# Moving the key and value projections, the gating input and half of a depthwise convolution in a two-layer hybrid decoder

## The diff under test

- For panels 1, 2, 3, 5, 6 and 7 the keys and values (12 of the 16 steps of `inb`) are projected and evicted earlier: those of panel i+2 in steps 12 to 23 of the down projection of window i, those of panel 1 in the attention of panel 0. Only the four query steps stay in `inout`.
- For panels 2, 3, 5, 6 and 7 the projection of the gating unit's input (`ina` 8 and 9, `gu`) comes behind the output projection, the mixing result is taken up behind the normalisation of panel i+1, and the gating unit's norm goes into the up projection.
- From panel 2 on, the second group of channels of the convolution goes to GpSimd, two instructions for each tap (product into `ct`, sum into `acc`), but for its first tap. VectorE keeps the first group, 24 of its taps in `inout`.
- Banks of PSUM for projections in the time of an attention come from the three that it doesn't use.
- At the start TensorE waits for the first constants only; layer vectors and the other constants load behind the input. The constants for means become plain ones, and the scale goes into ScalarE's `Ln`.

```diff
+INB_ORDER = [list(range(16)) for i in range(8)]
+AHEAD = (1, 2, 3, 5, 6, 7)
+for _i in AHEAD:
+    INB_ORDER[_i] = list(range(4, 16)) + list(range(4))
+INB_POS = [{g: n + 1 for n, g in enumerate(o)} for o in INB_ORDER]
+N_SEC = 24
+K_SPLIT = 2
...
+    def sec_steps(a, n):
+
+        for t in range(n):
+            k = sec.get(a, 0)
+            sec[a] = k + 1
+            if a < K_SPLIT:
+                add("cv", a, k)
+            else:
+                add("cv", a, 2 * k, 0)
+                add("cv", a, 2 * k + 1, 0)
+                add("cv", a, k, 1)
...
-            for t in range(3):
-                add("cv", a, t)
+            sec_steps(a, 3)
...
+        late = a in AHEAD and a >= 2
         if a is not None:
-            add("ina", a, 8)
-            add("gu", a, 0)
-            add("ina", a, 9)
-            add("gu", a, 1)
+            if not late:
+                add("ina", a, 8)
+                add("gu", a, 0)
+                add("ina", a, 9)
+                add("gu", a, 1)
             add("sgr", a)
...
         if a is not None:
+            if late:
+                add("ina", a, 8)
+                add("gu", a, 0)
+                add("ina", a, 9)
+                add("gu", a, 1)
             add("mx", a, 0)
             add("mx", a, 1)
-            add("mt", a, 0)
-            add("mt", a, 1)
-            add("inb", a, 0)
-            add("inb", a, 1)
+            if not late:
+                add("mt", a, 0)
+                add("mt", a, 1)
+                add("inb", a, 0)
+                add("inb", a, 1)
+            ks = INB_ORDER[a][2:] if a not in AHEAD else [2, 3]
...
         if a is not None:
+            if late:
+                add("inb", a, 0)
+                add("inb", a, 1)
+                add("mt", a, 0)
+                add("mt", a, 1)
             add("ev", a, 0)
             add("ev", a, 1)
             add("sgq", a, 0)
             add("sgq", a, 1)
-            for k in range(2, 16):
+            for k in ks:
...
+            if a in AHEAD:
+                sec_steps(a, 6)
...
+        done_0 = N_SEC if a is not None and a >= K_SPLIT else 12
...
+        if a is not None and a >= K_SPLIT and not early:
+            k_up = 25
+        k0_in = done_0
+        k0_up = 31 if early else k_up if a is not None and a < K_SPLIT else N_SEC
         for u in range(44):
             add("up", i, u)
+            if u == 2 and i + 1 in AHEAD and i >= 1:
+                add("sgm", a)
+                add("sgx", a)
+                add("sgs", a, 0)
+                add("sgs", a, 1)
             todo = []
             while a is not None and done_k < 31 and 12 + (k_up - 12) * (u + 1) // (37 if early else 44) > done_k:
-                todo += [("cv", a, done_k, 0), ("cv", a, done_k, 1)]
+                add("cv", a, done_k, 1)
                 done_k += 1
+            while a is not None and done_0 < k0_up and k0_in + (k0_up - k0_in) * (u + 1) // (37 if early else 44) > done_0:
+                todo.append(("cv", a, done_0, 0))
+                done_0 += 1
...
+            if x in AHEAD and 12 <= n < 24:
+                add("inb", x, n - 8)
+                add("ev", x, n - 8)
...
-        if n < 8:
-            add("n1q", 1, n)
-        elif n == 8:
+        if n < 4:
+            add("n1q", 1, 2 * n)
+            add("n1q", 1, 2 * n + 1)
+        elif n == 4:
             add("n1m", 1)
             add("n1r", 1)
-        elif n < 17:
-            add("n1s", 1, n - 9)
+            for m in range(8):
+                add("n1s", 1, m)
+        elif n >= 6:
+            add("inb", 1, n - 2)
+            add("ev", 1, n - 2)
...
-        _c = min(range(8) if _s[0] in _free_run else (5, 6, 7), key=lambda b: (_age[b], b))
+        _c = min(range(8) if _s[0] in _free_run and not _open else (5, 6, 7), key=lambda b: (_age[b], b))
...
+                elif k == "cv" and i >= K_SPLIT and s[3] == 1 and s[2] > 0:
+                    t = s[2]
+                    e.wait_ge(sm["cg"], 31 * i + t)
+                    e.tensor_scalar_mul(out=ct[:, :], in0=hc[:, 1, t:t + 512],
+                                        scalar1=pvc(i, PV_CW + 31 + t)).then_inc(sm["cx"], 1)
+                    e.wait_ge(sm["cx"], 30 * (i - K_SPLIT) + t)
+                    e.tensor_tensor(out=acc[:, 1, :], in0=acc[:, 1, :], in1=ct[:, :], op=ALU.add).then_inc(sm["cg"], 1)
...
-            e.wait_ge(sm["cst"], 48)
+            e.wait_ge(sm["cst"], 16)
...
-                    e.activation(out=r1[:, :], in_=ps[:, b, :], func=AF.Ln, bias=eps[:, :]).then_inc(sm["l1"], 1)
+                    e.activation(out=r1[:, :], in_=ps[:, b, :], func=AF.Ln, scale=1 / 1024, bias=eps[:, :]).then_inc(sm["l1"], 1)
...
-                        else:
-                            e.wait_ge(sm["cv"], max(62 * i + 2 * t + c - 1, 0))
+                        elif c == 0 or i < K_SPLIT:
+                            e.wait_ge(done, 31 * i + t)
                             e.scalar_tensor_tensor(out=acc[:, c, :], in0=hc[:, c, t:t + 512],
                                                    scalar=pvc(i, PV_CW + 31 * c + t), in1=acc[:, c, :],
-                                                   op0=ALU.mult, op1=ALU.add).then_inc(sm["cv"], 1)
+                                                   op0=ALU.mult, op1=ALU.add).then_inc(done, 1)
```

More of the change, by code:

```diff
@@ L133, in inout @@
                 if a is not None and m in (5, 6, 7):
-                    add("cv", a, m - 2)
+                    sec_steps(a, 1)
             add("n2q", o, 7)
@@ L168, in inout @@
                 if o is not None and 8 <= k < 14:
-                    add("cv", a, k - 2)
+                    sec_steps(a, 1)
+            if a in AHEAD:
+                sec_steps(a, 6)
     def chain(i):
@@ L229, in window @@
             while a is not None and done_k < 31 and k_up + (31 - k_up) * (n + 1) // 13 > done_k:
-                todo += [("cv", a, done_k, 0), ("cv", a, done_k, 1)]
+                add("cv", a, done_k, 1)
                 done_k += 1
+            while a is not None and done_0 < 31 and k0_up + (31 - k0_up) * (n + 1) // 13 > done_0:
+                todo.append(("cv", a, done_0, 0))
+                done_0 += 1
             if x is not None and 4 <= n < 12:
@@ L394 @@
 _last = [None] * 8
+_open = False
 _free_run = {"ina", "inb", "out", "mx", "sgm", "n2m", "setup"}
@@ L398 @@
         _i, _k = _s[1], _s[2]
+        _open = _k <= NSLOT[_i]
         if _k < NSLOT[_i]:
@@ L529, in _ @@
                     e.dma_start(out=cb[:, :], in_=cb_d).then_inc(sm["cst"], 16)
[L530 to L533, removed]
+            for l in range(L):
+                e.dma_start(out=pvt[l][:, :], in_=pv_d[l]).then_inc(sm["pv"], 16)
+            e.dma_start(out=ch[:, :], in_=ch_d).then_inc(sm["cs2"], 16)
+            e.dma_start(out=ones32[:, :], in_=cf_d[:, 0:128]).then_inc(sm["cs2"], 16)
             e.dma_start(out=trm[:, :], in_=cf_d[:, 128:256]).then_inc(sm["mk"], 16)
@@ L712, in _ @@
                         e.wait_ge(sm["s1"], 8 * i + m + 1)
-                        ins = e.matmul(ps[:, b, :], lhsT=on1024, rhs=hT1[:, m, :], start=m == 0, stop=m == 7)
+                        ins = e.matmul(ps[:, b, :], lhsT=ones, rhs=hT1[:, m, :], start=m == 0, stop=m == 7)
                     ins.then_inc(sm["m1"], 1)
@@ L737, in _ @@
                     free(s)
+                    if INB_POS[i][g] == 1:
+                        e.wait_ge(sm["h1"], 8 * i + 8)
                     if g < 8:
@@ L765, in _ @@
                         e.wait_ge(sm["sq"], 2 * i + c + 1)
-                        ins = e.matmul(ps[:, b, :], lhsT=on256, rhs=yT[:, 2 + c, :], start=c == 0, stop=c == 1)
+                        ins = e.matmul(ps[:, b, :], lhsT=ones, rhs=yT[:, 2 + c, :], start=c == 0, stop=c == 1)
                     ins.then_inc(sm["ms"], 1)
@@ L816, in _ @@
                         e.wait_ge(sm["aq"], 4 * i + p + 1)
-                        ins = e.matmul(ps[:, b, :], lhsT=on512, rhs=yT[:, 4 + p, :], start=p == 0, stop=p == 3)
+                        ins = e.matmul(ps[:, b, :], lhsT=ones, rhs=yT[:, 4 + p, :], start=p == 0, stop=p == 3)
                     ins.then_inc(sm["ma"], 1)
@@ L821, in _ @@
                     free(s)
-                    e.wait_ge(sm["cv"], 62 * i + 62)
+                    e.wait_ge(sm["cv"], 31 * i + 31)
+                    e.wait_ge(sm["cg"], 31 * i + 31)
                     for c in range(2):
@@ L830, in _ @@
                     for c in range(2):
-                        ins = e.matmul(ps[:, b, :], lhsT=on256, rhs=yT[:, c, :], start=c == 0, stop=c == 1)
+                        ins = e.matmul(ps[:, b, :], lhsT=ones, rhs=yT[:, c, :], start=c == 0, stop=c == 1)
                     ins.then_inc(sm["mv"], 1)
@@ L858, in _ @@
                         e.wait_ge(sm["s2"], 8 * i + m + 1)
-                        ins = e.matmul(ps[:, b, :], lhsT=on1024, rhs=hT2[:, m, :], start=m == 0, stop=m == 7)
+                        ins = e.matmul(ps[:, b, :], lhsT=ones, rhs=hT2[:, m, :], start=m == 0, stop=m == 7)
```

(9 more changed lines are left out.)

46 lines of the change are left out of this document (23 added, 23 removed).

## The program it belongs to

```python
p = rmsnorm(x, g_mix[l]) @ w_in[l]
a_val, a_gate, b_u, b_v, c_q, c_k, c_v = jnp.split(p, splits, axis=-1)
h = a_val * jax.nn.sigmoid(a_gate)
h = causal_dwconv(h, conv_w, conv_b)                # 31 taps, 256 channels
y_a = jax.nn.silu(layernorm(h, ln_g, ln_b))
u = jax.nn.gelu(b_u, approximate=False)
vv = layernorm(jax.nn.gelu(b_v, approximate=False), g, b)
y_b = u * (causal 128x128 position mixing of vv per head + b_s)
y_c = stick_breaking_attention(c_q, c_k, c_v)       # 8 heads of 64, causal
y = jnp.concatenate([_rms(y_a), _rms(y_b), _rms(y_c)], axis=-1) * g_out[l]
x = x + y @ w_out[l]
up = causal_dwconv(rmsnorm(x, g_ffn[l]) @ w_up[l], ffn_conv_w[l], ffn_conv_b[l])   # width 3
gate, val = jnp.split(up, 2, axis=-1)
x = x + (jax.nn.silu(gate) * val) @ w_down[l]       # inner width 2816
```

## Where the time went without the edit

| | before |
|---|---|
| time of the profiled execution | 2378.37 us |
| its span on the slowest core | 2376.8 us (cores 2356.4 to 2376.8) |
| TensorE busy | 2021.1 us (85%) |
| VectorE busy | 1573.8 us (66%) |
| ScalarE busy | 1526.9 us (64%) |
| GpSimd busy | 472.2 us (20%) |
| one tap of the convolution on VectorE, mean | 800 ns (480 of them, 365.2 us) |
| one gate-times-value product on GpSimd, 128x1024 | 2381 ns (88 of them) |

### Profiler output for the unedited kernel

The page is one execution under the profiler, slowest core; times in us unless marked ns, Lnnn a source line. Parts: engine busy times, 40 slices in busy tenths (PEclk is TensorE's granted clock), DMA queues, the critical chain, the costliest instruction groups (busy, mean ns, idle before and its releaser), DMA issues.

```text
span 2376.8 us, 37695 instructions; the slowest of 8 cores (2356.4 to 2376.8 us)
## 1 busy us (share of the span) xinstructions
PE 2021.1 (85%) x9560; PEld 814.6 (34%) x9560; DVE 1573.8 (66%) x2422; ACT 1526.9 (64%) x2189; POOL 472.2 (20%) x497
## 2 busy tenths in 40 slices
PE   2769878988789988799888988899778998889898
PEld 1325332443224422234433533334222342223343
DVE  1757776588644878555886677758875487754583
ACT  1454775557776688894445467665768659889351
POOL 0010341012310023300241022211231101221032
PEclk9769998999899988899999999999998999889899
DMA  8628987744456434366676533344222351112443
GB/s 199 153 54 181 222 170 165 211 124 125 99 138 177 146 98 116 84 165 190 158 168 164 182 107 98 101 139 170 89 68 86 102 195 65 59 37 68 142 142 116
DMA packets 107052, 313.24 MB, mean 132 GB/s; under 512 B 12320, under 2 KB 13344, under 8 KB 106272
## 3 DMA queue, kind: packets, MB, share of 16 engines
q1 hardware_dynamic: 95904, 261.54, 34.2%
q0 software_dynamic: 10944, 49.29, 13.8%
HBM read 318.64 MB, written 66.06 MB: 162 GB/s over the span
## 4 chain that ended last, share of the span: by engine, by line
PE 50%; ACT 20%; DVE 13%; issue 13%; DMA 2%; POOL 1%; ACTq 1%; DVEq 0%; SPq 0%; POOLq 0%
PE ps L870 13%; PE ps L883 8%; PE ps L741 5%; PE ps L851 5%; ACT e L1001 4%; ACT sp L1016 4%; PE ps L730 4%; ACT L900 3%; PE ps L799 3%; ACT f L1007 3%; DVE acc L1234 3%; PE ps L790 2%; DVE e L1202 2%; PE ps L778 2%; DVE f L1211 2%
## 5 line engine op out<-in xcount | busy, mean ns | idle before, releaser
L870 PE MATMUL ps<-hT,W 128*128 128x512 bf16 x2816 | 680.1, 396 | 99.7 <-DVE G L1279 70.6
L870 PEld LDWEIGHTS ps<-hT,W 128*128 128x128 bf16 x2816 | 270.4, 101 | 467.1 <-issue 200.1
L1001 ACT ACTIVATE e<-ps 128x1024 bf16<-128x1024 f32 (+2 forms) x320 | 285.4, 892 | 160.6 <-PE ps L783 83.1
L1016 ACT ACTIVATE sp<-e 128x1024 f16<-128x1024 bf16 (+2 forms) x320 | 297.2, 929 | 141.8 <-DVE e L1202 132.2
L1202 DVE TENSOR_SCALAR e<-e 128x1024 bf16<-128x1024 bf16 (+2 forms) x320 | 171.4, 536 | 297.3 <-ACT e L1001 296.9
L1234 DVE SCALAR_TENSOR_TENSOR acc<-hc,pv,acc 128x512 f32<-128x512 f32 x480 | 365.2, 800 | 0.1
L883 PE MATMUL ps<-actb,W 128*128 128x512 bf16 x1408 | 354.7, 395 | 0.9 <-POOL actb L646 0.9
L1007 ACT ACTIVATE f<-ps 128x1024 bf16<-128x1024 f32 (+2 forms) x320 | 286.1, 894 | 30.6 <-PE ps L799 28.7
L1211 DVE TENSOR_TENSOR f<-e,f 128x1024 bf16<-128x1024 bf16 (+2 forms) x320 | 216.2, 676 | 107.7 <-ACT f L1007 105.1
L646 POOL TENSOR_TENSOR actb<-G,V 128x1024 bf16<-128x1024 f32 x88 | 208.0, 2381 | 328.2 <-ACT G L1102 325.9
L799 PE MATMUL ps<-sp,chs 128*128 128x512 f16 (+3 forms) x640 | 183.3, 370 | 86.6 <-ACT sp L1016 85.4
(11 more groups left out here) (108 smaller groups left out, 2082.1 us busy)
## 6 DMA issues: line engine op xcount, KB each, us to landing
W<-wb SPq DMA_DIRECT2D x252, 512.0 KB, 3.7
W<-wb SPq DMA_DIRECT2D x112, 352.0 KB, 3.1
xr<-xs SPq DMA_DIRECT2D x96, 256.0 KB, 3.6
W<-w POOLq DMA_DIRECT2D x36, 512.0 KB, 10.0
xr<-x SPq DMA_DIRECT2D x72, 256.0 KB, 4.5
wb<-W SPq DMA_DIRECT2D x36, 512.0 KB, 9.8
wb<-w POOLq DMA_DIRECT2D x36, 512.0 KB, 7.2
xs<-X SPq DMA_DIRECT2D x32, 256.0 KB, 5.0
```

The lines of the kernel that those rows point to most:

```text
L870: ins = e.matmul(ps[:, b, :], lhsT=wt[:, 256 * kk + c:256 * kk + c + 128], rhs=hT2[:, kk, :], start=kk == 0, stop=kk == 7)
L1001: e.activation(out=ee[g % 3][:, :, c0:512], in_=ps[:, 0:2, c0:512], func=AF.Exp).then_inc(sm["e1"], 1)
L1016: e.activation(out=sp[g % 2][:, :, c0:512], in_=ee[g % 3][:, :, c0:512], func=AF.Ln, bias=1.0).then_inc(sm["ln"], 1)
```

## Timing with the edit

New time over old: 1.0556, so slower.

The changed kernel takes 2512.88 us (median of 5 runs, 2507.05 to 2515.72) against 2380.54 us before: the ratio is 1.0556, with a 95% interval of 1.0539 to 1.0573. It is 132 us slower.

A forecast was written before the change was run, and what follows sets the result against it. TensorE was taken to bound the kernel between windows, with no engine full in the up projection. Gains of 25 + 12 + 8 + 5 = 50 us, less some 5 for gaps, gave 2335 us, range 2275 to 2400 us.

The forecast's parts named there:

- The down projection grows by 9 us: Down projection: with about 9 us free and a 0.96 clock to win back, plus 12 ScalarE evictions, it grows 9 us.
- 14.3 us leave each time between windows: Between windows, bound by TensorE: moving keys (114.9/8) and values (57.2/8) out takes 14.3 us of TensorE away each time.
- The convolution is nearly even: Convolution taps on GpSimd: VectorE's relief and its stretched SBUF instructions nearly cancel, a gain of 5 us in all.
- The row behind the forecast's price: Evidence for VectorE stretching where GpSimd is busy: 14 taps took 17.75 us, 1.27 us each, beside the gate products.
- two instructions of 1140 ns: GpSimd taps: 30 taps of two instructions, each near a square's 1140 ns, add some 65 us of GpSimd per panel.
- expected the attention's products to be hit: Attention: GpSimd's stretching of VectorE's SBUF instructions would hit its products and the normalisations too; no separate size.
- allowed 5 us for it: In front of the up projection: few projection steps are left to cover the normalisation; gaps cost some 5 us.
- Panel 1's keys and values were to gain 12 us: Panel 1's keys and values go into an attention that fills TensorE little: a gain of 12 us.
- The start was to gain 8 us: Start: TensorE waited 33.9 us for the last of the constants; 8 us of that should go.
- The way to the other side: Attention chain: GpSimd holds up VectorE some 15 us a panel for six panels, giving about 2400 us; slower had 0.22.
- gains of 45 us: Whole kernel: the 50 us sum of gains, less some 5 us for gaps in front of the up projection.
- a gain of 25 us: Keys and values moved into the down projection: 5 us left for each of five panels, 25 us.

The follow-up runs named there:

- both parts undone: The changed kernel with all convolution taps back on VectorE and keys, values and gating input projected where they stood before: 2371.15 us, ratio 0.9961 to the kernel before.

## Afterwards

### Why the prediction was wrong

The main cause of the 132 us is the earlier projection of keys and values: with the gating unit's input behind the output projection it costs 74.3 us by itself (2445.5 us against 2371.2 with both parts undone). It makes the down projections 86 us longer and the up projections 51 us, and takes 56 us out of the start and the times between windows. The second cause is that GpSimd's taps slow down VectorE: half the taps on GpSimd cost 54.7 us by themselves (2425.8 us). Together the two cost 12.7 us more than their sum. The rest of the change gains a little: with both parts undone the kernel ran at 0.996 of before.

**"The down projection grows by 9 us": the first step that failed.** The forecast took about 9 us of idle TensorE and a clock of 0.96 as room for 14.3 us of keys and values. The 9 us came from a stretch whose start was 19 us late; by its matmuls the down projection of panel 1 is 110.6 us long with 94.2 us of TensorE, so 16.4 us were idle at a clock of 0.92. More room made no smaller growth. It was 19.2 us a window in the changed kernel (485.6 to 581.8 us for five) and 17.2 us with all taps on VectorE (491.1 to 576.9), on the slowest core; the medians over the eight cores give 17.0 and 17.6 us. Here are these five down projections, with both parts undone and then with only the taps back on VectorE; the columns are start:end, length, busy time of TensorE, its weight loads, VectorE, ScalarE and GpSimd, the mean granted clock of TensorE, and DMA.

```profile
344.00:441.20 97.20, 78.13 (x359) 28.32 (x358) 56.34 (x91) 63.13 (x75) 23.12 (x28) 0.93 0.66 155
...
1475.20:1567.00 91.80, 78.35 (x359) 28.34 (x358) 59.90 (x91) 62.92 (x75) 25.39 (x22) 0.94 0.31 97
...
sum 491.00, PE 413.31 PEld 146.43 DVE 275.11 ACT 347.11 POOL 112.02; mean PE 82.66 PEld 29.29 DVE 55.02 ACT 69.42 POOL 22.40
```

```profile
349.90:465.40 115.50, 95.24 (x455) 39.07 (x454) 55.61 (x91) 68.16 (x87) 23.18 (x27) 0.93 0.59 152
...
1514.80:1633.30 118.50, 97.70 (x455) 39.67 (x454) 59.54 (x91) 68.69 (x87) 25.73 (x22) 0.90 0.29 93
...
sum 576.90, PE 491.55 PEld 197.75 DVE 273.64 ACT 372.46 POOL 112.45; mean PE 98.31 PEld 39.55 DVE 54.73 ACT 74.49 POOL 22.49
```

TensorE was idle for 491.0 - 413.3 = 77.7 us of the five without the moved work and for 576.9 - 491.6 = 85.3 us with it: in sum there is no less idle time, although 78.2 us of busy time came in. In windows 1 and 5 it is that simple: TensorE is busy for 13.5 and 13.1 us more, and the stretches are 13.1 and 12.4 us longer. The idle time of such a stretch comes in short waits along the attention's chain: in window 0 of the kernel before, TensorE waited 9 times, 11.4 us in all, for a logarithm of ScalarE, and VectorE 12 times, 16.6 us, for an exponential. Work that TensorE's fixed order puts between two steps of that chain delays the next step and everything behind it; that is how I read the growth. The 14.3 us per window also became 15.6 us; the moved matmuls had run at a granted clock of 1.00 (2.4 GHz) between windows and now ran at a mean of 0.90 to 0.95, between that and 1.2 GHz. With seven of eight of these matmuls left out, and all evictions and loads kept, the time fell from 2445 to 2392 us and the five down projections by 54.1 us, 10.8 of the 12.5 us taken out of each. So some two thirds of the growth of 85.8 us go with the matmuls themselves. The last 31.8 us stay without them, 28.1 of it in windows 0, 3 and 4, and there the trace has waits of a new kind. The moved steps share three banks with the chain of the convolution's norm. In the changed kernel TensorE waits ahead of two value steps (L819) until ScalarE frees such a bank (L1106, L1120), and ahead of a third until it evicts a value tile (L1065). From the timeline of window 0:

```profile
420.15 1.34 PE L819 MATMUL ps<-W,hT 128*128 128x256 bf16 x8 [2.25 <-ACT r L1106]
...
436.71 1.03 PE L819 MATMUL ps<-W,hT 128*128 128x256 bf16 x8 [2.60 <-ACT v L1065]
...
444.44 0.87 PE L819 MATMUL ps<-W,hT 128*128 128x256 bf16 x4 [2.56 <-ACT r L1120]
```

The groups of the moved steps in the down projection of window 0 (349.9 to 465.4 us), with only the taps back on VectorE:

```profile
L819 PE MATMUL ps<-W,hT 128*128 128x256 bf16 x64 | 9.8, 304 | 7.4 <-ACT v L1065 2.6 <-ACT r L1120 2.6 <-ACT r L1106 2.3
L814 PE MATMUL ps<-hT,W 128*128 128x512 bf16 x32 | 8.3, 406 | 4.8 <-DVE acc L1318 3.0 <-DVE hT L1219 1.8
```

That is 12.3 us of idle TensorE ahead of the moved steps in window 0, and it is 6.5 us in window 3, 12.3 in window 4 and nothing in windows 1 and 5: 31.1 us in all, 24.4 of them for the emptying of a bank and 6.7 for the normalised input (L1219). With seven eighths of the matmuls left out these waits still sum to 31.4 us. In the same three windows TensorE's other idle time fell from 46.9 to 24.6 us. So gaps were filled there, but the waits of the moved steps took more than was won. No run gave these steps banks of their own, so what that would bring stays open.

**"14.3 us leave each time between windows": right for TensorE, but given back.** The forecast counted on 14.3 us for each of five panels. With the taps on VectorE, these five stretches fell by 55 us (52.0 to 39.8 us ahead of window 2), short of 71.5 us. But the up projections behind them grew by 51 us. Between windows VectorE is busy for 34 of 52 us, and its taps there had been free beside TensorE's work. With fewer matmuls to stand beside, work of VectorE slid into the up projection: six taps more in each of six (26 instead of 20 in window 0, 50 instead of 44 in window 1), and for five of them the norm of the gating unit. There VectorE is as loaded as TensorE (120.7 and 118.7 of 146.4 us in window 1 with both parts undone). The sums over the six up projections of windows 0, 1, 2, 4, 5 and 6, with both parts undone, then with only the taps back on VectorE:

```profile
sum 880.70, PE 737.41 PEld 272.40 DVE 700.73 ACT 668.58 POOL 224.97; mean PE 122.90 PEld 45.40 DVE 116.79 ACT 111.43 POOL 37.50
```

```profile
sum 931.60, PE 752.49 PEld 275.94 DVE 743.84 ACT 681.51 POOL 224.62; mean PE 125.42 PEld 45.99 DVE 123.97 ACT 113.58 POOL 37.44
```

43.1 us more of VectorE, 50.9 us more of time. Running the last twelve of a panel's taps ahead of the up projection on 2 of 512 columns took 36.3 us of VectorE and 33 us of time out of the up projections, and 35 us off the whole (2410.5 us); six of the twelve had run there before the move too, so the six displaced ones are worth less than that. Spreading the twelve over the up projection changed little (2448.8 us). Putting the gating unit's input back ahead of the output projection took 13.3 us of VectorE and 10.4 us of time out of these six up projections and 8 us off the whole (2437.6 us). Per us of VectorE's work that is 0.92 and 0.78 us of time, so the 43.1 us account for some 34 to 40 of the 51 us, an estimate from these two runs. The rest stays open; TensorE was also busy for 15.1 us more there with the same matmuls, at a granted clock of 0.92 instead of 0.94 in window 0 and 0.90 instead of 0.92 in window 1. The forecast had no term for VectorE's work that is displaced.

**"The convolution is nearly even": the wrong size.** The mechanism was named (GpSimd stretches VectorE's instructions on SBUF), but priced so low that the relief of VectorE outweighed it by 5 us. With all taps left on VectorE and GpSimd executing its 360 instructions on a scratch tile that nobody reads, the kernel went from 2371.2 to 2446.9 us: 75.8 us for the interference and the room in GpSimd's list alone. Giving the taps away for real cost 54.7 us, so the relief of VectorE was worth about 75.8 - 54.7 = 21.1 us in all panels together, less what handing the sum from engine to engine costs (GpSimd was busy with the scratch tile for 538 us and with the real taps for 554 us). Window 1's up projection with both parts undone, and then with only the GpSimd taps:

```profile
493.20:639.60 146.40, 118.71 (x525) 44.56 (x522) 120.73 (x169) 102.29 (x162) 39.63 (x47) 0.92 0.44 116
```

```profile
494.70:650.60 155.90, 120.86 (x525) 45.80 (x523) 108.82 (x143) 101.64 (x162) 95.38 (x87) 0.89 0.46 116
```

VectorE executes 26 instructions fewer, saves 11.9 us of busy time instead of the 21 us that 26 taps of 810 ns are worth, and the stretch is 9.5 us longer. The row behind the forecast's price, 14 taps in 17.75 us, was a mixture: eight of them took 0.74 to 0.75 us and six 1.6 to 2.8 us. What stretches is told by the kinds of operands. In the changed kernel taps take 954 ns (800 before) and the normalisation, whose tensors are all in SBUF, 1115 ns (746 before); the width-3 convolution, whose input comes from PSUM, keeps 749 ns (748 before). The Trainium skill, SBUF — State Buffer, section "Who interferes with whom", says that a VectorE instruction with two SBUF inputs contends with a GpSimd instruction that reads SBUF, and that the ports the two engines share are an exclusive lock. The traces agree for the taps and the normalisation (746 to 1115 ns). But an instruction with a single tensor in SBUF stretches too, and it stands in the attention's chain: the upper bound put on the exponentials (e<-e), before and in the changed kernel:

```profile
L1202 DVE TENSOR_SCALAR e<-e 128x1024 bf16<-128x1024 bf16 x224 | 133.0, 594 | 241.2 <-ACT e L1001 240.9
```

```profile
L1278 DVE TENSOR_SCALAR e<-e 128x1024 bf16<-128x1024 bf16 x224 | 144.8, 646 | 305.2 <-ACT e L1076 304.9
```

The 94 of them that meet a GpSimd instruction in the changed kernel take 951 ns in the mean, the other 130 take 426 ns. The forecast expected the attention's products to be hit; their mean stayed (771 and 770 ns). The price of a GpSimd tap was too low as well: 1.731 us for the product and 1.341 us for the sum, 3.07 us together, where two instructions of 1140 ns had been taken.

**The part that the two cost together.** The 12.7 us are a difference of four medians, and the runs of the changed kernel alone lie within 9 us, so their size is rough. Alone, the move brought the time between windows to 39.8 us ahead of window 2; in the changed kernel it is 47.9 us. With the key and value steps gone, only the four query steps cover the normalisation ahead of the up projection, and GpSimd's taps stretch that normalisation at the same moment. The timeline of the changed kernel: the query steps on TensorE (L814), the normalisation on VectorE (L1346), and the wait of the up projection (L944) for it.

```profile
833.36 8.75 PE L814 MATMUL ps<-hT,W 128*128 128x512 bf16 x31
...
846.62 5.30 PE L944 MATMUL ps<-hT,W 128*128 128x512 bf16 x16 [4.51 <-DVE hT L1346]
```

```profile
838.21 8.27 DVE L1346 SCALAR_TENSOR_TENSOR hT<-X,pv,r 128x512 bf16<-128x512 f32 x8 [3.16 <-ACT r L1140]
```

Before, the wait of the up projection for this normalisation was 7.3 us in the whole kernel; in the changed kernel it is 38.8 us. The forecast had allowed 5 us for it.

**The smaller terms.** Panel 1's keys and values were to gain 12 us: with all taps on VectorE the first up projection starts 7.3 us earlier than with both parts undone (216.3 against 223.6 us, medians over the eight cores; on the two slowest cores of the table it is only 2.0 us) and then takes 6.8 us longer, so they gained next to nothing. The start was to gain 8 us: VectorE's first normalisation starts at 34.4 us instead of 39.1 us, 4.8 us earlier. The last constants weren't the only thing missing: after the change TensorE waits for the squares, and these for the input by DMA.

**The way to the other side.** The forecast named GpSimd holding up VectorE as the strongest reason for a slower kernel, at about 2400 us. By its own terms, 15 us for each of six panels against gains of 45 us, that path comes to about 2425 us. It is a part of the loss (54.7 us), but the larger part, keys and values in the down projection, had been counted as a gain of 25 us.

### What to carry to other kernels

Don't count the idle time of an engine inside a chain of short handovers as room for more of its work. Here the added matmuls cost about their full time (12.4 to 13.1 us for 13.1 to 13.5 us), and where they shared banks with another chain, waits of their own came on top. The test is to leave the matmuls out and see how much comes back, and how much doesn't. Moving an engine's work out of a stretch also takes away what the other engines did beside it, so count each engine's work in the stretch that gets shorter and ask where it goes. Before giving elementwise work to GpSimd, execute it on a scratch tile while VectorE keeps its own: what that costs (75.8 us here) must be less than what VectorE's relief is worth (21.1 us here).

### What the runs showed of the hardware

GpSimd's work slows VectorE by kinds of operands, not by load in general: with GpSimd executing 360 instructions more, a VectorE instruction on 512 columns with both inputs in SBUF (the normalisation) went from 746 to 1043 ns in the mean, and one of the same kind that reads PSUM stayed at 748 ns. In the changed kernel the latter took 749 ns also where it met a GpSimd instruction (94 of 176). An instruction with one bf16 tensor of 1024 columns in SBUF and a constant took 426 ns alone and 951 ns where it met one. A product with a column of scalars on GpSimd (128x512, f32) took 1.73 us, more than a sum of two tensors of the same shape with 1.34 us; the shortest of each took 1.56 and 1.26 us.
